# Scatter stage: one comparison for seven of eight one-hot rows of a lot, and the early tiles weighed three lots behind

## The edit

The two keys of a lot's four tokens are kept beside each other (`slot_key`), and so are its eight one-hot rows (`hot`: four rows of i, then four of j). VectorE makes the first seven rows with one comparison of 896 elements for each partition, in place of one of 512 and one of 384. ScalarE still makes the eighth row, which is now that of the lot's last token. GpSimd and TensorE wait for the one comparison. VectorE weighs the early columns of lot m-3, not of lot m-2, after it has made lot m.

```diff
-            for n, x in enumerate((k.slot_i, k.slot_j, k.slot_gate)):
-                nc.vector.tensor_copy(x[:, :], k.ps[:, RAW + n, 0:SEQ]).then_inc(slots_ready, 1)
+            for n, x in enumerate((k.slot_key[:, :, 0, :], k.slot_key[:, :, 1, :], k.slot_gate.rearrange("p (l t) -> p l t", t=LOT))):
+                nc.vector.tensor_copy(x, k.ps[:, RAW + n, 0:SEQ].rearrange("p (l t) -> p l t", t=LOT)).then_inc(slots_ready, 1)
...
-                for hot, slot, first in ((k.hot_i, k.slot_i, 0), (k.hot_j, k.slot_j, on_act)):
-                    many = lot - first
-                    keys = slot[:, bass.ds(token(i, n) + first, many)].unsqueeze(2).broadcast_to([P, many, NK])
-                    nc.vector.tensor_tensor(hot[:, n * lot + first:(n + 1) * lot, :], iota[:, 0:many, :], keys,
-                                            ALU.is_equal).then_inc(one_hot, 1)
+                keys = slot_keys[:, bass.ds(token(i, n) * 2, many)].unsqueeze(2).broadcast_to([P, many, NK])
+                nc.vector.tensor_tensor(k.hot[:, n, 0:many, :], iota, keys, ALU.is_equal).then_inc(one_hot, 1)
...
-            lagged(dve, one_hots, weigh_early, 2)
+            lagged(dve, one_hots, weigh_early, 3)
...
-                    pool.wait_ge(one_hot, (i * lots + n) * 2 + 1)
-                    hot = k.hot_i[:, n * lot:(n + 1) * lot, :]
+                    pool.wait_ge(one_hot, i * lots + n + 1)
+                    hot = k.hot[:, n, 0:lot, :]
...
-                    pe.wait_ge(one_hot, (i * lots + n) * 2 + 2)
+                    pe.wait_ge(one_hot, i * lots + n + 1)
...
-                hot = k.hot_j[:, n * lot, :]
+                hot = k.hot[:, n, 2 * lot - 1, :]
```

More of the change, by code:

```diff
@@ L73 @@
 EARLY = 28
-RAW, SPLIT = 4, 2
+RAW, SPLIT, LOT = 4, 2, 4
 SUMS_LATE = 3
@@ L2459, in _ @@
             dve.wait_ge(turned, 1)
-            for n, x in enumerate((k.slot_i, k.slot_j, k.slot_gate)):
-                nc.vector.tensor_copy(x[:, :], k.ps[:, RAW + n, 0:SEQ]).then_inc(slots_ready, 1)
+            for n, x in enumerate((k.slot_key[:, :, 0, :], k.slot_key[:, :, 1, :], k.slot_gate.rearrange("p (l t) -> p l t", t=LOT))):
+                nc.vector.tensor_copy(x, k.ps[:, RAW + n, 0:SEQ].rearrange("p (l t) -> p l t", t=LOT)).then_inc(slots_ready, 1)
 def scatter_stage(k):
-    nc, lot, lots, late = k.nc, 4, 4, NK - EARLY
+    nc, lot, lots, late = k.nc, LOT, 4, NK - EARLY
     turns_all = SEQ // (lots * lot)
-    on_act = 1
+    many = 2 * lot - 1
     iota_psum = k.ps[:, 7, 0:NK]
-    iota = iota_psum.unsqueeze(1).broadcast_to([P, lot, NK])
+    iota = iota_psum.unsqueeze(1).broadcast_to([P, many, NK])
+    slot_keys = k.slot_key.rearrange("p l s t -> p (l s t)")
     token = lambda i, n: (i * lots + n) * lot
@@ L2528, in _ @@
                     for u in range(lot):
-                        last = nc.tensor.matmul(k.ps[:, n, u * NK:(u + 1) * NK], k.hot_i[:, n * lot + u, :],
-                                                k.hot_j[:, n * lot + u, :], start=True, stop=True)
+                        last = nc.tensor.matmul(k.ps[:, n, u * NK:(u + 1) * NK], k.hot[:, n, u, :],
+                                                k.hot[:, n, lot + u, :], start=True, stop=True)
                     last.then_inc(spread, 1)
@@ L2537, in one_hots @@
                 act.wait_ge(spread, i * lots + n + 1)
-                hot = k.hot_j[:, n * lot, :]
+                hot = k.hot[:, n, 2 * lot - 1, :]
                 nc.scalar.activation(hot, k.const("iota"), ACT.Abs, scale=-1.0,
-                                     bias=k.slot_j[:, bass.ds(token(i, n), 1)]).then_inc(distance, 1)
+                                     bias=slot_keys[:, bass.ds(token(i, n) * 2 + 2 * lot - 1, 1)]).then_inc(distance, 1)
                 act.wait_ge(distance, i * lots + n + 1)
@@ L2732, in second_block @@
     k.weight = k.chunk
-    k.slot_i, k.slot_j, k.slot_gate = (sb(scope, f"slot_{n}", SEQ) for n in ("i", "j", "gate"))
+    k.slot_key, k.slot_gate = sb(scope, "slot_key", SEQ // LOT, 2, LOT), sb(scope, "slot_gate", SEQ)
     k.gelu, k.gated = sb(scope, "gelu", 2, SEQ), sb(scope, "gated", SEQ)
-    hot = Carver(k.ring.rearrange("p s m -> p (s m)"))
-    k.hot_i, k.hot_j = hot(16, NK), hot(16, NK)
+    k.hot = Carver(k.ring.rearrange("p s m -> p (s m)"))(4, 2 * LOT, NK)
     gates = sb(scope, "gates", SEQ * NK)
```

## The computation

```python
idx = jnp.take_along_axis(cand_i, best_p, axis=-1)     # cand_i = key_i * 128 + key_j
gate = jax.nn.softmax(best_s, axis=-1)
...
act = jnp.einsum('td,thkd->thk', xb, u_tab[ib])
wgt = jax.nn.gelu(act) * gb
return jnp.einsum('thk,thkd->td', wgt, v_tab[ib])
```

## Where the time went without the edit

| what | before |
|---|---|
| median of 3 runs | 3476.53 us (3476.49 to 3480.88) |
| the profiled execution's own time | 3475.23 us |
| its span in the profile | 3473.2 us |
| busy over the span: TensorE, VectorE, ScalarE, GpSimd | 96%, 70%, 51%, 16% |
| first and last start of the 64 comparisons with `slot_i`, first scatter stage | 1675.4 and 1766.6 us |
| 1674 to 1783 us: busy TensorE, VectorE, ScalarE, GpSimd | 87.11, 92.41, 75.64, 67.46 us |
| granted TensorE clock there | 0.96 |

### Profiler output for the unedited kernel

One profiled execution on the slowest core, in us unless ns is written; L12 is line 12 of the kernel. 1 busy time (PEld: TensorE's weight loads), 2 busy tenths in 40 slices (PEclk: granted clock), 3 DMA queues, 4 the chain that ended last, 5 costly groups with the idle time before them and its releaser, 6 DMA issues. The chain is left out here.

```text
span 3473.2 us, 64732 instructions
## 1 busy us (share of the span) xinstructions
PE 3320.4 (96%) x20448; PEld 2883.7 (83%) x20448; DVE 2431.8 (70%) x4837; ACT 1765.1 (51%) x3349; POOL 542.9 (16%) x444
## 2 busy tenths in 40 slices
PE   7899999999999998999899999999999889999999
PEld 5767776778769998889778999998889778999998
DVE  5667776767566775569777777766659787677776
ACT  5443343333356655646754445444656764444544
POOL 0000000000000001558720000000648730000000
PEclk9989999999999998999999999999999999999999
DMA  5125434435225554335135555555335125555554
GB/s 206 40 79 178 159 130 134 139 119 169 64 62 176 158 181 154 115 122 170 36 127 188 187 187 186 186 186 183 122 110 170 61 98 190 187 186 187 186 187 157
DMA packets 139223, 508.81 MB, mean 146 GB/s; under 512 B 15968, under 2 KB 16352, under 8 KB 138208
## 3 DMA queue, kind: packets, MB, share of 16 engines
q1 hardware_dynamic: 138384, 504.56, 44.9%
q10 hardware_dynamic: 720, 2.71, 0.2%
HBM read 506.16 MB, written 1.05 MB: 146 GB/s over the span
## 5 line engine op out<-in xcount | busy, mean ns | idle before, releaser
L332 ACT ACTIVATE split<-ring 128x512 fp32r<-128x512 f32 (+1 forms) x1660 | 1039.7, 629 | 1395.5 <-PE ps L218 1353.7
L341 DVE TENSOR_TENSOR split<-ring,split 128x512 fp32r<-128x512 f32 (+1 forms) x1364 | 932.5, 687 | 635.7 <-ACT split L332 615.8
L218 PEld LDWEIGHTS ps<-h2T,split 128*128 128x128 f32 x7776 | 967.7, 192 | 27.5 <-DVE h2T L579 5.4
L218 PE MATMUL ps<-h2T,split 128*128 128x256 f32 x7776 | 983.5, 284 | 4.4 <-DVE gates L2135 2.3
L218 PE MATMUL ps<-split,chunk 128*128 128x512 f32 x3072 | 735.3, 391 | 0.0
L341 POOL TENSOR_TENSOR split<-ring,split 128x512 fp32r<-128x512 f32 x296 | 389.3, 1331 | 2182.2 <-ACT split L332 2176.2
L218 PEld LDWEIGHTS ps<-split,chunk 128*128 128x128 f32 x3072 | 563.9, 188 | 111.0 <-DVE chunk L2678 1.1
L218 PE MATMUL ps<-hT,split 128*128 128x512 f32 (+1 forms) x3504 | 634.7, 341 | 6.4 <-DVEq L316 3.4
L218 PEld LDWEIGHTS ps<-hT,split 128*128 128x128 f32 x3504 | 538.1, 189 | 102.5 <-DVE hT L581 11.7
L2529 PE MATMUL ps<-ring 128*128 128x128 f32 x1024 | 148.9, 292 | 47.6 <-POOL ring L2517 30.6
L2529 PEld LDWEIGHTS ps<-ring 128*128 128x128 f32 x1024 | 129.2, 199 | 67.3 <-issue 36.5
(11 more groups left out here) (353 smaller groups left out, 3151.8 us busy)
## 6 DMA issues: line engine op xcount, KB each, us to landing
ring<-peer_uv SPq DMA_DIRECT2D x456, 512.0 KB, 4.1
ring<-w_up SPq DMA_DIRECT2D x88, 512.0 KB, 3.9
ring<-w_choose SPq DMA_DIRECT2D x88, 512.0 KB, 3.6
ring<-w_mixing SPq DMA_DIRECT2D x68, 512.0 KB, 3.6
ring<-w_merge SPq DMA_DIRECT2D x64, 512.0 KB, 4.1
ring<-w_down SPq DMA_DIRECT2D x44, 512.0 KB, 3.6
mix_row_ring<-w_mod SPq DMA_DIRECT2D x40, 512.0 KB, 3.7
ffn_row_ring<-w_mod SPq DMA_DIRECT2D x40, 512.0 KB, 4.1
```

The lines of the kernel that those rows point to most:

```text
L218: ins = nc.tensor.matmul(out, lhsT(a), rhs(b), start=first and n == 0, stop=last and n == len(PASSES) - 1)
L332: self.nc.scalar.activation(self.split[:, self.half_slot(s), 0, cols], self.ring[:, self.slot(s), cols], ACT.Copy).then_inc(self.high_read ...
L341: (ops or self.nc.vector).tensor_tensor(self.split[:, self.half_slot(s), 1, cols], self.ring[:, self.slot(s), cols], self.split[:, self.ha ...
```

## On the chip

Run time stayed within half a per cent, down by 0.33%.

The changed kernel takes 3470.78 us (median of 20 runs, 3464.15 to 3489.54), against 3481.46 us for the kernel before in 20 runs beside it. The medians lie 10.7 us apart. The ratio is 0.9967, with a 95% interval of 0.9956 to 0.9979: 11.5 us less by it, with 7 to 15 us in the interval. The three runs of before from which the forecast was subtracted had a median of 3476.53 us, 4.9 us lower than the 20.

The account below looks back on a forecast made before the run. Rings of waits, no full engine, bound the two 64-lot scatter stages; the next ring gives 1.32 us a lot, saving 0.13 us in each of 128 lots, 16.6 us, less 0.8, so 16 us: 3460.5 us, range 3454 to 3468.

Parts of the forecast that it names:

- a ring of waits through comparison, gating, matmuls, copy and weighing: Scatter stages before the change: 4.22 us over three lots, 1.41 us each; after it 4.64 us over four, 1.16 us each.
- mean of 1.45 us: Scatter stage before the change: distance between comparisons over the whole stage, 91.2 us over 63 gaps.
- 0.04 us "for the loop's turns": Scatter stage before the change: about 0.04 us a lot above the ring's 1.41 us, put down to the loop's turns.
- the price of a comparison of 896 elements: VectorE's merged comparison: 0.69 + 3 x 0.14 = 1.11 us, since 128 elements more cost 0.69 - 0.55.
- the gating would then start 0.4 us later: GpSimd's gating in each lot: starts 0.42 us later behind the longer comparison, making the first ring 4.64 us.
- VectorE's own need of 1.25 us a lot: VectorE in the scatter stages: about 0.61 + 0.42 + 0.22 us a lot, setting the pace alone at the range's lower end.
- the ring of matmuls, copy, Abs and Relu over two lots: TensorE and ScalarE in the scatter stages: 2.58 us for two lots, 1.29 each, tighter than VectorE's need.
- 0.15 to the matmuls: Second ring's handover from the Relu's end to the next matmuls: 0.15 us, within the 2.58 us for two lots.
- the 0.03 that it allowed for the loop's turns: Added to the second ring's 1.29 us a lot for the loop's turns, giving 1.32 us.
- the ends of the stage: Scatter stages' ends, and everything outside the stages: forecast to stay as they are.
- 0.4 us for each stage, for the later first gating: Start of both scatter stages: later first gating takes 0.8 us in all off the 16.6 us saved.
- The strongest way to a slower kernel: Later gating still closes the ring over three lots: 0.14 us a lot more, about 3495 us; slower by over 0.2% given 0.03.

## Review

### Why the prediction had the direction and the rings right, and the time wrong

The forecast was a drop of 16 us to 3460.5 us, in a range of 3454 to 3468. The kernel takes 3470.78 us, outside the range. About half of that miss of 10.3 us is the level: the kernel before ran at 3481.46 us in the 20 runs of the comparison, 4.9 us above the three runs from which the drop was taken. That part is bad luck with three runs. The rest is the drop itself, 10.7 us by the medians, 11.5 us by the ratio (0.9967), and 9.4 us by the two stages of the traces. As a drop the range was 8.5 to 22.5 us, so the measured one lies in it, near its lower end.

**Main cause.** The gain comes from weighing the early tiles three lots behind, and only from that. With the lag alone the two stages took 84.9 and 85.1 us in place of 95.2 and 94.8 us, 20.0 us less; the single comparison, in the form in which it was put in, gives 10.6 us of them back (90.2 and 90.5 us). Most of that is not the comparison's own length but TensorE's waits, which the change made alike: behind ScalarE's Relu, TensorE's queue then has one more wait to carry out before the weights load. With one comparison and TensorE's wait for it left out, as another wait implies it, the stages took 85.3 and 85.7 us, 9.6 us less than in the changed kernel. With two comparisons, the new lag and waits like the changed kernel's they took 89.2 and 89.2 us, 8.3 us more than with the lag alone. What is left, 1 to 2 us, was not taken apart.

**Right: what set the pace before.** The forecast said that no engine was full, and that a ring of waits through comparison, gating, matmuls, copy and weighing closed over three lots at 1.41 us each. In the steady part a lot took 1.42 us. With one comparison and the old lag this ring was longer by the comparison's 0.4 us, and the lots stood 1.576 us apart, where 1.56 was worked out from it; with the new lag alone it was the Relu that ended TensorE's wait, in every lot from the fifth on, and no longer the gating. The forecast's mean of 1.45 us holds a slow start beside that pace (1.61 us a lot in the first eight), so its 0.04 us "for the loop's turns" is in good part the start.

**Right: the price of a comparison of 896 elements.** 1.11 us was forecast, 1.09 us measured. Also right: that the gating would then start 0.4 us later, and that over four lots this would cost nothing: in the steady part it ended 0.5 to 0.9 us ahead of the weights. VectorE's own need of 1.25 us a lot was put too high, 1.18 us measured and 1.22 with the loop's turn once ScalarE's copy was put two lots behind; that had no part in the result.

**Right: which ring came next.** The forecast named the ring of matmuls, copy, Abs and Relu over two lots as the tightest of those left. In the trace after, TensorE's wait is ended by the Relu, and with ScalarE's copy put two lots behind the lots fell from 1.351 to 1.244 us.

**Wrong: the size of that ring.** The sum took "0.15 to the matmuls" from the end of the Relu, the time that gating to matmuls had taken in the kernel before, and so 2.58 us for two lots, 1.29 for a lot. It had no term for what the change does to TensorE's waits. Measured, it was 0.25 us to the matmuls in most lots (0.22 to the weights), 0.29 in the pair from 1716.57 to 1719.27, and 2.65 to 2.72 us for two lots of the first stage, so 1.345 us for a lot in the steady part. With 0.25 in place of 0.15 the forecast's own sum gives 1.34 us, and 1.37 with the 0.03 that it allowed for the loop's turns; the mean from matmuls to matmuls was 1.361 and 1.366 us in the two stages. So this term, 0.05 us a lot, is about 6 us over 126 gaps, and the two stages gave 6.6 us less than the 16 forecast. The cause is in TensorE's own queue in the changed kernel (waits that stand apart from the matmul, with their length in ns and their start in us):

```profile
L2524 PEldq EVENT_SEMAPHORE  x1: 51/51/51, 1719.0 to 1719.0; - x1
...
L2525 PEldq EVENT_SEMAPHORE  x1: 51/51/51, 1719.2 to 1719.2; - x1
```

By the semaphores that the trace keeps with these rows, L2524 waits for ScalarE's row alone and begins when the Relu has ended, at 1718.98 us. L2525 waits for the gating and the comparison and comes behind it, though GpSimd's gating of that lot had ended by 1718.31. Only then do the weights load, at 1719.24; they carry the wait for the weighing. With two comparisons and the new lag there is one separate wait instruction for a lot, and it waits for the gating and the Relu together:

```profile
L2527 PEldq EVENT_SEMAPHORE  x1: 648/648/648, 1722.2 to 1722.2; - x1
```

This one begins at 1722.2, when the gating has ended, and stays open until the Relu has: 1722.18 + 0.65 = 1722.83, and the weights load at 1722.85, 0.07 us after the Relu. The wait for the weighing is then on a register instruction, and that for the comparison on the weights. The Trainium skill's page "Perfetto Trace Analysis", in "Identifying Dependency Chains", says that an instruction that waits for several engines may get EventSemaphore instructions put ahead of it for the further conditions. The trace agrees: one or two such rows stand ahead of each lot's weights. Their price here: the two rows of the changed kernel start 0.11 to 0.15 us apart, and with their order exchanged the weights came 0.11 us after the Relu, and the lots 1.308 us apart.

Both directions were run. With one comparison and three waits for TensorE the weights came 0.07 us after the Relu and the lots 1.281 us apart; with two comparisons and four waits like the changed kernel's it was 0.22 us and 1.334 us. With as many separate waits, one comparison and two come out within about 0.02 us a lot of each other.

**Right by TensorE's starts: the ends of the stage.** The forecast took 0.4 us for each stage, for the later first gating, and held that the ends otherwise stay. The first matmuls start 2.47 us behind the first comparison, in place of 2.07, and from the last lot's matmuls to the last weighing's end it is 1.97 us in both kernels. The comparisons give another picture: from the last one's start to the last weighing's end the stage took 4.0 us before and 5.1 us after. VectorE runs further ahead of TensorE, whose steady matmuls start 2.8 to 3.3 us behind a lot's comparison in place of 2.05. So the gaps between comparisons give 11.5 us and the end takes 2.1 of them back; those between matmuls give 10.2 us, and the starts take 0.8.

**The other side.** The strongest way to a slower kernel, that the later gating still closes the ring over three lots, was given 0.14 us a lot. It is what happens with one comparison and the old lag (0.13 us a lot, 1.0041 of the time before), and not with the new one.

### What to carry to other kernels

Where no engine is full, write down each ring of waits as its length over the number of lots that it spans: one more lot of lag can be worth more than any instruction saved, and after it the next ring sets the pace. In that next ring, price each handover by the wait that comes last in it, in the order in which the waiting engine carries its waits out; the wait that is satisfied last belongs last, and a wait that another implies can go. And test the two halves of a change by themselves: here one half gave 20 us over the two stages, and the other took half of it away.

### What the runs showed of the hardware that was not expected

- VectorE's comparison and weighing together took 1.18 us of a lot with one comparison (1723.09 to 1724.27 with the copy two behind) and 1.24 to 1.25 us with two, so merging saves it about 0.06 us a lot. That can count only where VectorE ends last, as with the copy two lots behind, the fastest of these kernels; two comparisons with the copy two behind were not run.
